# Up projection of an mLSTM block: the convolution path as three float32r products, with gate blocks among its tiles

## What was changed

The 16 tiles' products are made of float32r halves: `x` and the weights are split into a high half (ScalarE, rounded) and a low half (VectorE, the rest), and each product becomes three. Turns and gate products are put ahead of certain tiles (turns ahead of tiles 3, 6, 9 and 12, products ahead of 5, 8, 11 and 14), the tails' turns ahead of the gate sums, and GpSimd adds the halves of `x` together into `xnT` at the end of the stage.

```diff
+TOP = 229344
+NWU = 3
 # stage_norm_in, ScalarE
-            act.activation(k.xnT[:, kt, 0:T], b[:, 0:T], ACT.Copy, scale=k.vecs2[:, kt:kt + 1]).then_inc(free, 1)
+            act.activation(k.xuh[:, kt, 0:T], b[:, 0:T], ACT.Copy, scale=k.vecs2[:, kt:kt + 1]).then_inc(k.xu_high, 1)
+        drained(act, k, "xTs")
+        act.activation(k.xuh[:, :, T:TA], k.xnT[:, :, T:TA], ACT.Copy).then_inc(k.xu_high, 1)
 # stage_norm_in, VectorE
+        for kt in range(KD):
+            b, free = full_bank(dve, k, ("xT", kt))
+            dve.wait_ge(k.xu_high, kt + 1)
+            dve.scalar_tensor_tensor(out=k.xul[:, kt, 0:T], in0=b[:, 0:T], scalar=k.vecs2[:, kt:kt + 1], in1=k.xuh[:, kt, 0:T],
+                                     op0=ALU.mult, op1=ALU.subtract).then_inc(free, 1)
         b, free = full_bank(dve, k, "xTs")
         dve.tensor_tensor(k.xnT[:, :, T:TA], b[:, 0:KD * S].rearrange("p (a b) -> p a b", b=S),
                           k.vecs2[:, 0:KD].unsqueeze(2).to_broadcast([128, KD, S]), ALU.mult).then_inc(free, 1)
+        dve.wait_ge(k.xu_high, KD + 1)
+        dve.tensor_tensor(k.xul[:, :, T:TA], k.xnT[:, :, T:TA], k.xuh[:, :, T:TA], ALU.subtract).then_inc(k.xu_low, 1)
 # stage_up
+    TURNS_AT, PRODUCTS_AT = [3, 6, 9, 12], [5, 8, 11, 14]
+    def upper(act, f):
+        if f >= NWU:
+            bank, n = k.bank_of[("up", f - NWU, 1)]
+            act.wait_ge(k.bank_full[bank], n)
+        act.activation(k.wuh[:, f % NWU, :, :], whole(act, f), ACT.Copy).then_inc(k.wu_high, 1)
+    def lower(dve, f):
+        src = whole(dve, f)
+        dve.wait_ge(k.wu_high, f + 1)
+        dve.tensor_tensor(low(f // 4)[:, :, 128 * (f % 4):128 * (f % 4) + 128], src, k.wuh[:, f % NWU, :, :],
+                          ALU.subtract).then_inc(k.wu_low, 1)
 # TensorE
+        pe.wait_ge(k.xu_low, 1)
         for c in range(4):
-            w = chunk(pe, k, CH_UP + c)
             for m4 in range(4):
                 f = 4 * c + m4
-                if c and m4 == 1:
-                    gate_products(c - 1)
+                if f in PRODUCTS_AT:
+                    gate_products(PRODUCTS_AT.index(f))
+                if f in TURNS_AT:
+                    turn_blocks(TURNS_AT.index(f))
                 if f == 3:
...
                 for hf, (t0, t1) in enumerate(HALF):
                     b, full = open_bank(pe, k, ("up", f, hf))
+                    pe.wait_ge(k.wu_low, f + 1)
                     for kt in range(KD):
-                        m = pe.matmul(b[:, 0:t1 - t0], w[:, kt, 128 * m4:128 * m4 + 128], k.xnT[:, kt, t0:t1],
-                                      start=kt == 0, stop=kt == KD - 1)
+                        w_hi, w_lo = k.wuh[:, f % NWU, kt, :], low(c)[:, kt, 128 * m4:128 * m4 + 128]
+                        x_hi, x_lo = k.xuh[:, kt, t0:t1], k.xul[:, kt, t0:t1]
+                        pe.matmul(b[:, 0:t1 - t0], w_hi, x_hi, start=kt == 0, stop=False)
+                        pe.matmul(b[:, 0:t1 - t0], w_hi, x_lo, start=False, stop=False)
+                        m = pe.matmul(b[:, 0:t1 - t0], w_lo, x_hi, start=False, stop=kt == KD - 1)
                     m.then_inc(full, 1)
             k.chunk_last[CH_UP + c] = k.bank_of[("up", f, 1)]
-            turn_blocks(c)
-        gate_products(3)
...
                 x0 = 3 + 256 * hf
+                drained(pe, k, ("up", f, hf))
 # the turns of the tails now stand ahead of the "gate" sums instead of behind them
 # GpSimd
+        bank, n = k.bank_of[("up", FT - 1, 1)]
+        pool.wait_ge(k.bank_full[bank], n)
+        for kt in range(KD):
+            pool.tensor_tensor(k.xnT[:, kt, 0:T], k.xuh[:, kt, 0:T], k.xul[:, kt, 0:T], ALU.add)
         drained(pool, k, ("tail", 3))
 # ScalarE
+        for f in range(NWU):
+            upper(act, f)
         act.wait_ge(k.pad_clear, 2)
...
                     m.then_inc(free, 1)
+                if f + NWU < FT:
+                    upper(act, f + NWU)
 # VectorE
+        for f in range(NWU):
+            lower(dve, f)
...
         for f in range(FT):
             conv(f)
-            if f % 4 == 3:
-                keep_blocks(f // 4)
-            if f % 4 == 0 and f:
-                keep_gate_weights(f // 4 - 1)
-        keep_gate_weights(3)
+            if f + NWU < FT:
+                lower(dve, f + NWU)
+            if f + 1 in TURNS_AT:
+                keep_blocks(TURNS_AT.index(f + 1))
+            if f + 1 in PRODUCTS_AT:
+                keep_gate_weights(PRODUCTS_AT.index(f + 1))
+        # the two copies into tails stand here now, ahead of the parts, instead of behind xms
```

More of the change, by code:

```diff
@@ L315, in stage_up @@
     parts = sb("parts", [128, TA])
-    tails = sb("tails", [128, FT, 27])
+    tails = nc.alloc_sbuf_tensor_at("tails", [128, FT, 27], F32, offset=TOP - 4 * NWU * KD * 128)
     tail_rows = crow
@@ L320, in stage_up, with whole, low @@
     q4 = FT // 4
+    TURNS_AT, PRODUCTS_AT = [3, 6, 9, 12], [5, 8, 11, 14]
+    def whole(eng, f):
+        return chunk(eng, k, CH_UP + f // 4)[:, :, 128 * (f % 4):128 * (f % 4) + 128]
+    def low(c):
+        return k.wring_low[:, c % NW, :].rearrange("p (a b) -> p a b", b=512)
+    def upper(act, f):
[8 more added lines that the diff above has]
+                          ALU.subtract).then_inc(k.wu_low, 1)
     @block.tensor
@@ L389, in _ @@
             m.then_inc(full, 1)
[L390 to L394, removed]
         pe.wait_ge(k.tails_ready, 2)
@@ L400, in _ @@
             m.then_inc(full, 1)
+        for hf, (t0, t1) in enumerate(HALF):
+            drained(pe, k, ("parts", hf))
+            b, full = open_bank(pe, k, ("gate", hf))
+            pe.matmul(b[0:4, 0:t1 - t0], k.fold[:, 0:4], parts[:, t0:t1], start=True, stop=True)
+            pe.matmul(b[32:36, 0:t1 - t0], k.fold[:, 4:8], parts[:, t0:t1], start=True, stop=True).then_inc(full, 1)
     @block.sync
@@ L487, in _ @@
             conv(f)
-            if f % 4 == 3:
-                keep_blocks(f // 4)
-            if f % 4 == 0 and f:
-                keep_gate_weights(f // 4 - 1)
-        keep_gate_weights(3)
+            if f + NWU < FT:
[4 more added lines that the diff above has]
+                keep_gate_weights(PRODUCTS_AT.index(f + 1))
+        dve.tensor_copy(tails[:, :, 0:3], k.xp[:, :, T:T + 3]).then_inc(k.tails_ready, 1)
+        dve.tensor_copy(tails[:, :, 3:27].rearrange("p f (b j) -> p f b j", j=3), k.xs[:, :, :, 4:7]).then_inc(k.tails_ready, 1)
         dve.wait_ge(k.bif_here, 32)
@@ L501, in _ @@
         dve.tensor_copy(k.xms[:, :, :].rearrange("p f (b i) -> p f b i", i=SI), k.xs[:, :, :, 3:7])
-        dve.tensor_copy(tails[:, :, 0:3], k.xp[:, :, T:T + 3]).then_inc(k.tails_ready, 1)
-        dve.tensor_copy(tails[:, :, 3:27].rearrange("p f (b j) -> p f b j", j=3), k.xs[:, :, :, 4:7]).then_inc(k.tails_ready, 1)
         for r in range(4):
@@ L2761, in build @@
         k.rows_read = sem("rows_read")
+        k.xu_high = sem("xu_high")
+        k.xu_low = sem("xu_low")
+        k.wu_high = sem("wu_high")
+        k.wu_low = sem("wu_low")
         k.wr_high = sem("wr_high")
@@ L2795, in build @@
             k.headsel = sb("headsel", [AH, AH, 128], where=mlstm)
+            k.wuh = over(nc, "wuh", [128, NWU, KD, 128], TOP - 4 * (NWU * KD * 128))
+            k.xuh = over(nc, "xuh", [128, KD, TA], TOP - 4 * (NWU * KD * 128 + KD * TA))
+            k.xul = over(nc, "xul", [128, KD, TA], TOP - 4 * (NWU * KD * 128 + 2 * KD * TA))
             with ExitStack() as c:
```

## The computation

```python
h = _rmsnorm(x, norm_pre)                  # 544 tokens x 1024
up = h @ w_up                              # 1024 x 4096
xm, z = up[..., :A_INNER], up[..., A_INNER:]        # A_INNER = 2048
xpad = jnp.concatenate([conv0.astype(xm.dtype), xm], axis=1)
xconv = conv_b + xpad[:, 0:s] * conv_w[0]
for j in range(1, A_CONV):                 # A_CONV = 4
    xconv = xconv + xpad[:, j:j + s] * conv_w[j]
xc = jax.nn.silu(xconv)
conv_new = xpad[:, s:]
q = _headwise(xc, w_q)                     # blocks of 4 x 4
k = _headwise(xc, w_k)
v = _headwise(xm, w_v)
gates = (jnp.concatenate([q, k, v], axis=-1) @ w_if + b_if).astype(f32)
```

## The kernel as it stood

| | |
|---|---|
| median of three runs | 1582.45 us (1581.33 to 1584.3) |
| the profiled execution | 1584.48 us, span 1582.8 us, mean granted clock 0.948 |
| PE busy | 1438.3 us, 91% |
| PEld busy | 1050.9 us, 66% |
| DVE busy | 676.1 us, 43% |
| ACT busy | 465.3 us, 29% |
| POOL busy | 176.9 us, 11% |
| PE, the tiles' products (L367), 20 to 190 us | 122.3 us |
| DVE, convolution of a tile (L463 once, L465 three times) | 574 and 824 ns each |
| PE, a group of 12 turns of blocks (L333) | 1.47 us |
| PE idle ahead of the gate stage's products (L1138), until DVE `wl` L1171 | 10.9 us |

### Its profile

The page is one execution under the profiler, slowest core; times in us unless marked ns, Lnnn a source line. Parts: engine busy times, 40 slices in busy tenths (PEclk is TensorE's granted clock), DMA queues, the critical chain, the costliest instruction groups (busy, mean ns, idle before and its releaser), DMA issues. The chain is left out here.

```text
span 1582.8 us, 24467 instructions
## 1 busy us (share of the span) xinstructions
PE 1438.3 (91%) x9493; PEld 1050.9 (66%) x9493; DVE 676.1 (43%) x1388; ACT 465.3 (29%) x1108; POOL 176.9 (11%) x229
## 2 busy tenths in 40 slices
PE   6999489999998499999795999999999999999877
PEld 5888365656564299876674999888666555555555
DVE  1543333747564733515721332005032545445646
ACT  4111132423231322424421231122102333333433
POOL 4000031222130000000002210100000000010020
PEclk9999689999999699999897999996999999999998
DMA  6110025676777733232853323003130313141421
GB/s 179 54 54 0 6 80 187 206 246 201 236 246 250 265 107 107 70 107 72 307 190 103 99 79 121 1 6 107 54 103 26 104 48 107 64 107 55 115 74 57
DMA packets 92744, 182.03 MB, mean 115 GB/s; under 512 B 10023, under 2 KB 24003, under 8 KB 91427
## 3 DMA queue, kind: packets, MB, share of 16 engines
q1 hardware_dynamic: 89382, 163.76, 31.4%
q0 software_dynamic: 3248, 16.72, 3.2%
HBM read 133.82 MB, written 54.95 MB: 119 GB/s over the span
## 5 line engine op out<-in xcount | busy, mean ns | idle before, releaser
L1934 PE MATMUL ps<-xnT,wring 128*64 128x256 f32 (+1 forms) x1536 | 184.0, 398 | 1.3 <-PEq L2637 1.3
L1934 PEld LDWEIGHTS ps<-xnT,wring 128*64 128x64 f32 x1536 | 112.0, 138 | 64.3 <-issue 6.2
L367 PE MATMUL ps<-xnT,wring 128*128 128x288 f32 (+1 forms) x512 | 122.3, 401 | 1.0 <-PEq L2796 1.0
L962 DVE SCALAR_TENSOR_TENSOR wring<-wring,nbw,ps 128x512 f32<-128x512 f32 x128 | 87.0, 741 | 64.4 <-PE ps L672 64.3
L367 PEld LDWEIGHTS ps<-xnT,wring 128*128 128x128 f32 x512 | 99.3, 195 | 21.1 <-ACT xnT L287 1.1
L2386 ACT ACTIVATE P<-ps,nmx 128x128 f32<-128x128 f32 (+3 forms) x128 | 66.3, 522 | 121.5 <-DVE nmx L2414 121.4
L1307 PE MATMUL ps<-wh,xl 128*128 128x512 f32 x224 | 88.9, 397 | 0.0
L1138 PE MATMUL ps<-xh,wh 128*128 128x256 f32 (+1 forms) x256 | 75.2, 294 | 10.9 <-DVE wl L1171 10.9
L2414 DVE TENSOR_REDUCE nmx<-ps 128x1 f32<-128x128 f32 (+3 forms) x128 | 56.9, 486 | 62.7 <-PE ps L2244 56.6
L1139 PE MATMUL ps<-xl,wh 128*128 128x256 f32 (+1 forms) x256 | 74.8, 292 | 0.0
L1140 PE MATMUL ps<-xh,wl 128*128 128x256 f32 (+1 forms) x256 | 74.3, 290 | 0.0
(11 more groups left out here) (465 smaller groups left out, 2807.5 us busy)
## 6 DMA issues: line engine op xcount, KB each, us to landing
wring<-in_state_C_dram SPq DMA_DIRECT2D x32, 1024.0 KB, 6.2
out_dram<-wring SPq DMA_DIRECT2D x32, 1024.0 KB, 8.2
wring<-in_a_w_up_dram SPq DMA_DIRECT2D x8, 2048.0 KB, 8.8
wring<-in_b_w_in_dram SPq DMA_DIRECT2D x8, 2048.0 KB, 9.5
wring<-in_a_w_down_dram SPq DMA_DIRECT2D x4, 2048.0 KB, 8.0
craw<-in_cache_kv_dram SPq DMA_DIRECT2D x64, 128.0 KB
arena<-in_cache_kv_dram SPq DMA_DIRECT2D x32, 256.0 KB, 3.8
arena<-in_cache_win_dram SPq DMA_DIRECT2D x8, 1024.0 KB, 6.0
```

The costliest lines, as they stand in the source:

```text
L367: m = pe.matmul(b[:, 0:t1 - t0], w[:, kt, 128 * m4:128 * m4 + 128], k.xnT[:, kt, t0:t1], start=kt == 0, stop=kt == KD - 1)
L962: dve.scalar_tensor_tensor(out=c, in0=c, scalar=nbws[:, h % 2, 2 * S + s:2 * S + s + 1], in1=b[:, :], op0=ALU.mult, op1=ALU.add).then_inc( ...
L1934: m = pe.matmul(b[64 * par:64 * par + 64, 0:t1 - t0], w[:, kt, x:x + DH], k.xnT[:, kt, t0:t1], start=kt == 0, stop=kt == KD - 1)
```

## A guess before measuring

The prediction took TensorE to bound the projection's tiles. From 1582.5 us it took 7.5 us for an earlier last product and 11 us behind it, giving 1564 us, range 1556 to 1572.

## On the chip

Change in run time: -0.3%.

| | before | changed |
|---|---|---|
| median of six runs each | 1583.91 us (1581.33 to 1584.3) | 1578.8 us (1576.16 to 1582.51) |
| profiled execution, its span | 1584.48, 1582.8 us | 1582.51, 1580.6 us |
| mean granted clock | 0.948 | 0.942 |
| PE, DVE, POOL busy | 1438.3, 676.1, 176.9 us | 1423.2, 708.7, 190.3 us |

The changed kernel takes 0.997 of the time before (95% interval 0.996 to 0.9981): 5 us less, where 18.5 us less was forecast. It is faster by a difference that can be measured, but the time lies outside the forecast range of 1556 to 1572 us.

The account below looks back on a forecast made before the run.

Parts of the forecast that it names:

- The bound: In the projection's tiles TensorE is the bound; the stage ends in a barrier, so what is saved there reaches the end.
- The products, the first step that failed: In the 16 tiles, 768 float32r products take 98.90 us, as in the gate stage, against 120 us: 21 us saved.
- The stand ahead of the fourth tile: TensorE stands 5 us while the fourth weight tile's low half waits on VectorE behind state rows' copy and first convolution.
- Start, turns and products moved in: Before the first product, x halves, first weight tile and semaphores add 4.5 us; last turn and gate product among tiles, 4 us.
- Behind the last product, the second step that failed: After the last product, sums wait only some 5 us for last convolution, copy and SiLU: 11 us less until next stage.
- GpSimd's eight sums, about 10 us, end before the tails' store: At the stage's end, GpSimd's eight sums take about 10 us and end before the tails' store.
- The tails: At the stage's end, turning the tails earlier gains nothing, since VectorE takes them behind the gates.
- The sum: Whole kernel: 1582.5 less 7.5 (last product earlier) less 11 (behind it) gives 1564 us.
- The rival: Clock granted at 0.8 through the new products: 124 us instead of 99, kernel 1589 us; slower was given 0.03.

## Afterwards

### Why the prediction was wrong

The changed kernel takes 0.997 of the time before, 1578.8 against 1583.91 us, where 1564 us were forecast. The direction was right. The main cause of the small gain is that the stage gives back much of what the float32r halves and the earlier turns save. The tiles' products became 14.9 us shorter and not 21, because TensorE's clock was halved in five tiles (10.0 us over full clock, against 3.8 us in the kernel before). And GpSimd's sums, run beside VectorE's last convolution, cost 5.2 us behind the last product.

**The bound.** The forecast said that TensorE bounds the tiles and that a gain in the stage reaches the end. It held roughly. The next stage began 7.6 us earlier, and the kernel was 5 us faster. With the state rows' turn moved one tile ahead, the two numbers were 16.1 us and 14.7 us (0.93% of 1584).

**The products, the first step that failed.** The 768 products were put at 98.90 us, which is what they take in the gate stage, and the old ones at 120 us, so 21 us were to be saved. The new ones took 106.2 us, start to start, and the old ones 121.1. At full clock a tile takes 6.01 us (96.2 us in all) where it took 7.33, so the price of a float32r product was right. The 120 us came near the truth by luck: they rest on 7.50 us a tile, read from the start of the first record to the end of the last, and the clock lost in the kernel before made up for it. What was mis-sized is the clock of the new products. The first half of the first tile, behind a stand of 5.7 us for the weights' first low half, took 5.46 us at a granted clock of 0.50 (1.2 GHz) where 2.98 is its time at full clock; in the kernel before TensorE stood 1.0 us there and began at full clock. The first half of the fourth tile, behind a 5 us stand, took 5.10 us instead of 3.07. Behind three of four groups of gate products the first half took 4.4 to 4.6 us. In the gate stage nothing stands between the tiles; here four turns of blocks and four groups of gate products do. With the gate products left out all four of those first halves took 3.07 us and the last product came 14.6 us earlier, of which 4.7 us are clock. That share is not new, though: the kernel before lost 3.5 us behind two of its three groups, so against it the gate products account for 1.3 us of the loss and the two stands for 4.7 us. The Trainium skill, "TensorE: Matmul & The Clock Gate", Part 1, says that the default state is the throttled one and that activity releases it. This case agrees behind the two stands, where the clock was at 1.2 GHz. Behind the gate products it fell although TensorE was busy for the whole 2.60 us, at a granted clock of 1.00, and there the trace decides.

**The stand ahead of the fourth tile.** It was forecast at 5 us and measured at 5.0 us. What was not counted is its clock. Turning the state rows one tile earlier took both away: the last product ended 8.6 us earlier and the kernel went to 0.9907 of before. With float32 products and the same placing the stand was there too, 4.85 us, for a PSUM bank and not for weights. The forecast did not see this second cause. In the changed kernel the trace names the weights' low half as what came last; how long the bank alone would have held TensorE there is not shown.

**Start, turns and products moved in.** The first product began 3.6 us later, forecast 4.5. The turns and products that moved in among the tiles were put at 4 us. What lies there besides the tiles and the stand went from 13.0 to 17.6 us, 4.6 us more, 0.6 of them a wait ahead of the fifth tile. Both held.

**Behind the last product, the second step that failed.** 11 us less were forecast and 5.9 us measured. "GpSimd's eight sums, about 10 us, end before the tails' store" looked only at when they end. They begin with the last product, and so run beside VectorE's last convolution, on which SiLU and the sums into `parts` wait. That convolution took 6.3 us instead of 3.1, and the next copy 1.25 us instead of 0.19. With the sums begun after the last SiLU it took 3.1 us again, TensorE stood 0.9 us for that SiLU and not 4.1, and the part behind the last product took 22.27 us: the 11.0 us less than the 33.31 us before that were forecast. The Trainium skill, "GPSIMD Engine Reference", section 8, names contention for VectorE instructions in a two-port mode or with two SBUF inputs. The trace agrees for those with two tensors, which went from 0.81 to 1.70 us each. The one with a single tensor went from 0.58 to 1.13 us; which mode it ran in the trace does not tell.

**The tails.** That their earlier turn gains nothing held, as VectorE copies them out behind the gates in every kernel.

**The sum.** The last product ended 1.75 us earlier and not 7.5: 6.1 us are the products and 0.6 us the wait ahead of the fifth tile, less a start that was 0.9 us earlier than forecast. The part behind it fell short by another 5.1 us. Together that is the 10.9 us between the forecast and the measured begin of the next stage. Between that point and the end another 2.5 us were lost by the medians, 5.4 us in the profiled execution. That part is not settled. All that follows the stage took 1392.8 us in the profile before and 1398.3 us in that of the changed kernel, and from 1392.6 to 1400.4 us in those of its variants, in no order that goes with their edits. In the end of the cell stage TensorE waited 11.5 us for state loads instead of 6.3 us, but with the state rows' turn moved a similar wait (9.4 us) went with no loss behind the stage. With the two edits together (the state rows' turn a tile earlier, GpSimd's sums after the last SiLU) the kernel took 0.9848 of before (0.9811 to 0.9885), at least the gain that was forecast.

**The rival.** A clock of 0.8 through the new products was named as the way to the slower side, for 25 us. The granted clock of the tiles' part fell from 0.97 to 0.91, stands included, and the new products took 7.3 us more than the 98.90 forecast. The mechanism was the one that acted, at a third of its size, and it belonged into the sum.

**The shares.** The placing with float32 products brought nothing (1.0006). It takes 11.75 us away behind the last product and puts 11.0 us among the tiles. The float32r halves on top of it, with the sums out of the way, brought 13.5 us, and the sums beside the convolution took 5.2 of them back. Another 2.4 us between those two kernels lie in how long the clock was halved in the one execution of each that was profiled.

### What to carry to other kernels

When a product is priced from another stage, price its surroundings too: what stands between the tiles there and here, since here stands of 5 us and groups of products with 8 columns were followed by half clock. Read the same stretches of the kernel before as well: part of that loss was already there and is no news of the change. Work that "ends in time" on an idle engine is free only if it does not run beside an instruction on the path: ask when it begins, and whether the engine that is waited for gets slower beside it (here 3.1 us became 6.3). Before moving work to an earlier place, count the buffers of the ring and who gives them back, because two groups placed ahead of one tile can make a wait that neither made alone (4.85 us here).

### What the runs showed of the hardware

- A 5 us stand of TensorE cost about 7 us: the first half tile behind it took 5.10 us instead of 3.07. A group of 24 records with 8 columns (2.6 us, at a granted clock of 1.00, TensorE busy throughout) was followed by a float32r half tile of 4.4 to 4.6 us in two or three of four cases in each execution profiled, and in none of four when a single product stood there. With float32 tiles it was two of three in the kernel before (5.4 us instead of 3.7) and two of four with the new placing. Which of the four it hits differs between kernels.
- GpSimd and VectorE slow each other: two-input float32 instructions of 128 x 568 went from 0.81 to 1.70 us, a copy of 128 x 48 from 0.19 to 1.25 us, and GpSimd's sums of 128 x 512 from 1.28 to 1.77 us each while they ran beside the two-input ones (9.90 and 11.83 us for all eight).
- A tile of 16 half-tile products takes 6.01 us as three float32r products each and 7.33 us in float32, start to start at full clock: the saving is 1.3 us of 7.3, and one half-clock stretch (1.6 us) takes away more than a tile's worth of it.
